# A hybrid decoder block: second selection over 64 sums with slot-innermost one-hots, another order in the attention loop, and weight loads issued a stage earlier

**Profiler page.** One profiled execution on the slowest core, in us unless ns is written; L12 is line 12 of the kernel. 1 busy time (PEld: TensorE's weight loads), 2 busy tenths in 40 slices (PEclk: granted clock), 3 DMA queues, 4 the chain that ended last, 5 costly groups with the idle time before them and its releaser, 6 DMA issues.

```text
span 3583.0 us, 51809 instructions; the slowest of 8 cores (3533.1 to 3583.0 us)
## 1 busy us (share of the span) xinstructions
PE 2698.2 (75%) x14984; PEld 1356.1 (38%) x14984; DVE 2336.1 (65%) x5884; ACT 1113.4 (31%) x1848; POOL 471.4 (13%) x442
## 2 busy tenths in 40 slices
PE   3523935654945434477889999999989999999998
PEld 1311413332424323333334444444444444444443
DVE  5665315553204999658999889998988987433333
ACT  4421214443114344412333323333333333211111
POOL 3323010000311222111111021011011101000000
PEclk8756968786978776689899999999999999999999
DMA  4258969423167554497656777666776766775663
GB/s 104 65 85 120 115 91 116 77 48 94 36 144 195 152 147 115 155 256 190 196 177 194 230 238 226 215 203 215 220 236 206 223 218 194 230 223 188 194 194 128
DMA packets 350111, 595.95 MB, mean 166 GB/s; under 512 B 34752, under 2 KB 180416, under 8 KB 335296
## 3 DMA queue, kind: packets, MB, share of 16 engines
q1 hardware_dynamic: 313712, 423.48, 38.1%
q0 software_dynamic: 36128, 169.16, 23.6%
HBM read 568.76 MB, written 185.07 MB: 210 GB/s over the span
## 4 chain that ended last, share of the span: by engine, by line
PE 40%; DVE 16%; issue 5%; DMA 5%; ACT 2%; SPq 2%; POOL 1%; DVEq 0%; ACTq 0%; POOLq 0%
PE P L1433 18%; PE P L1423 18%; PE P L1407 2%; DVE hbuf L1641 2%; DMA s_sb<-sd 1%; DMA Uall<-ub 1%; PE P L1375 1%; DVE hbuf L1623 1%; DVE two L1604 1%; DVE oh L1577 1%; DVE E L1604 1%; DVE trin L1591 1%; SPq L1276 1%; DMA two<-sk_b 1%; DVE E L1607 1%
## 5 line engine op out<-in xcount | busy, mean ns | idle before, releaser
L1433 PE MATMUL P<-hbuf 128*128 128x512 bf16 x4096 | 990.1, 385 | 90.7 <-DVE hbuf L1641 79.6
L1423 PE MATMUL P<-xgo,Uall 128*128 128x512 bf16 x4096 | 986.3, 384 | 43.7 <-DMA Uall<-ub 43.7
L1505 ACT ACTIVATE late<-P 128x512 bf16<-128x512 f32 x512 | 305.9, 598 | 1136.3 <-PE P L1423 1110.0
L1433 PEld LDWEIGHTS P<-hbuf 128*128 128x128 bf16 x4096 | 400.5, 99 | 604.1 <-issue 147.4
L1423 PEld LDWEIGHTS P<-xgo,Uall 128*128 128x128 bf16 x4096 | 396.2, 99 | 495.1 <-issue 72.2
L1623 DVE TENSOR_TENSOR hbuf<-late,wq 128x512 bf16<-128x512 bf16 x512 | 238.4, 466 | 301.6 <-ACT late L1505 297.8
L1641 DVE TENSOR_TENSOR hbuf<-P,hbuf 128x512 f32<-128x512 f32 x476 | 326.9, 687 | 114.2 <-PE P L1433 113.9
L1493 ACT CAST stg<-P 128x512 bf16<-128x512 f32 x512 | 275.7, 593 | 391.3 <-PE P L1407 390.4
L1309 POOL TENSOR_TENSOR oh<-oh,idxf 128x2048 bf16<-128x2048 bf16 x32 | 132.5, 4140 | 312.8 <-DVE oh L1574 271.3
L1318 POOL DMA_DIRECT2D mapd<-stg x64 | 36.0, 563 | 945.7 <-ACT stg L1493 945.4
L859 PE MATMUL P<-xnT,mix 128*128 128x512 bf16 x384 | 108.8, 434 | 56.7 <-POOL v_all L815 51.0
(11 more groups left out here) (228 smaller groups left out, 3527.7 us busy)
## 6 DMA issues: line engine op xcount, KB each, us to landing
Uall<-ub SPq DMA_DIRECT2D x512, 256.0 KB, 3.5
hbuf<-vb SPq DMA_DIRECT2D x512, 256.0 KB, 4.4
mapd<-stg POOLq DMA_DIRECT2D x64, 1024.0 KB, 6.0
wq<-mapd SPq DMA_DIRECT2D x64, 1024.0 KB, 7.4
ub<-peer_u POOLq DMA_DIRECT2D x32, 1024.0 KB, 11.6
vb<-peer_v POOLq DMA_DIRECT2D x32, 1024.0 KB, 12.2
sd<-Uall SPq DMA_DIRECT2D x16, 1024.0 KB, 7.3
s_sb<-sd SPq DMA_DIRECT2D x16, 1024.0 KB, 8.4
```

What stands on the lines that cost most here:

```text
L1423: ins = e.matmul(P[S % 2][:], lhsT=Ub[S % NU][:, k * 128:(k + 1) * 128], rhs=xg[g % 2][:, :, k, :], start=k == 0, stop=k == 7)
L1433: ins = e.matmul(P[2 + p.n % 2][:], lhsT=Wb[:, t % 16, (p.o // 2) * 128:(p.o // 2 + 1) * 128], rhs=Vb[:, t % 16, (p.o % 2) * 512:(p.o % 2 ...
L1505: e.activation(out=Ab[S % 3], in_=P[S % 2][:], func=AF.Gelu).then_inc(gel, 1)
```

**Old kernel.**

| what | before |
|---|---|
| timed runs | 3826.47 us median of 3 (3585.26 to 3863.34) |
| the profiled execution | 3584.61 us; span of its slowest core 3583.0 us |
| busy over the span | TensorE 75%, VectorE 65%, ScalarE 31%, GpSimd 13% |
| gated unit ends, attention starts | 470 us, 503 us; GpSimd's first instruction of attention waits 51.16 us for its own queue |
| attention steps | 529 to 862 us: 64 steps, 5.2 us each |
| VectorE in a full attention step | 1.29 us bias, 0.15 + 0.18 + 0.42 us normalising rows, 1.53 us scaling a projection |
| merge | first matmul about 885 us, last 1005 us |
| heads and first routing | 1005 to 1529 us |
| of these, 1160 to 1529 us (369 us) | VectorE busy 308.47 us, TensorE 163.47 us, granted clock 0.70 |
| main loop, 1529 to 3583 us; of it 2000 to 2600 us | TensorE busy 576.86 us, VectorE 552.51 us, granted clock 0.99 |

**Task.**

```python
def sliding_window_attention(q, k, v, q_norm_g, k_norm_g, rel_bias_table, sinks):
    q = rms_norm(q.reshape(bsz, seq, 4, 4, 64), q_norm_g)      # 16 heads, 4 key heads
    k = rms_norm(k.reshape(bsz, seq, 4, 64), k_norm_g)
    # blocks of 128 queries against the 256 keys of their own and the previous block
    scores = where(valid, einsum(q, k) * 0.125 + bias, NEG_INF)
    p = softmax(scores with one sink per head)
    return einsum(p, v)

h = h + (g_s5 * y_s5 + sigmoid(gate) * (y_attn @ w_attn)) @ w_out      # "merge", then "head"

def peer_mixer(xn, w_query, sub_keys, u_tab, v_tab):
    q = (xt @ w_query).reshape(t, 8, 2, 64)
    s = einsum('thkd,hknd->thkn', q, sub_keys)                 # two lists of 128 per head
    vals, idx = top_k(s, 16)
    cand = (vals[:, :, 0, :, None] + vals[:, :, 1, None, :]).reshape(t, 8, 256)
    best, pos = top_k(cand, 16)
    i1 = take_along_axis(idx[:, :, 0], pos // 16)              # slot -> first sub-key
    i2 = take_along_axis(idx[:, :, 1], pos % 16)               # slot -> second sub-key
    gate = softmax(best)
    # every token then meets its 8 * 16 experts i1 * 128 + i2 with weight gate
```

**Patch.**

1. Second selection: of the 256 sums of a head only 64 are made, in four rectangles of ranks (1 x 16, 3 x 8, 4 x 4, 8 x 1), by four GpSimd additions instead of one. A position among 64 is turned back into two ranks by fourteen small VectorE operations where there were five.
2. One-hots: laid out with the 16 slots innermost and the ranks outside them; the sum over ranks is made by halving additions over both one-hots together (8, 4, 2, 1) instead of two reductions.
3. Attention: in a step the scores and values now come first, then the mean square of the projection of the step before, the transposes, and this step's projection last. The start no longer waits for all memsets on every engine, and the first bias is masked on its own.
4. Loads: the mask goes in one stage earlier; the merge weights are cast into a layout by output column block, and the first two blocks of each are loaded during attention; the output and query weights are loaded during the merge, into the buffer that held the attention weights.

```diff
-                u, i = (B + 4) // 4, (B + 4) % 4
+                u, i = (B + 5) // 4, (B + 5) % 4
                 return (3 * u + i, u, i) if i < 3 and u < 16 else None
...
                     e.dma_start(out=esink[:], in_=sinks).then_inc(att_small, 16)
-                    for a in range(4):
-                        e.dma_start(out=BM[:, a, :], in_=bias_t[:, a, :]).then_inc(bias_in, 16)
+                    for a in range(1, 4):
+                        e.dma_start(out=BM[:, a, :], in_=bias_t[:, a, :]).then_inc(bias_in[1], 16)
+                    e.wait_ge(p_done, 40)
+                    e.wait_ge(wm_cast, 256)
+                    for i, src in ((0, wga_b), (1, wat_b)):
+                        for n in range(2):
+                            e.dma_start(out=wm[i][:, n, :, :], in_=src[n]).then_inc(wm_in, 16)
                     e.wait_ge(ao_out, NBK)
 
                 @block_.gpsimd
                 def _(e):
-                    e.dma_start(out=maskt[:], in_=mask_t).then_inc(mask_in, 16)
+                    e.memset(epsc[:], EPS).then_inc(pool_set, 1)
                     for i in range(2):
                         e.memset(qbd[i][:], 0.0).then_inc(pool_set, 1)
-                    e.memset(epsc[:], EPS).then_inc(pool_set, 1)
                     e.memset(v_all[:, :, :, 64:65], 1.0).then_inc(pool_set, 1)
-                    e.wait_ge(mask_in, 16)
-                    e.wait_ge(bias_in, 64)
                     for a in range(4):
-                        e.tensor_tensor(out=BM[:, a, :], in0=BM[:, a, :], in1=maskt[:], op=ALU.add).then_inc(bm_done, 1)
-                    for o, i in ((wga_b, w_in[:, 3072:4096]), (wat_b, w_attn), (wo_b, w_out), (wq_b, w_pq), (sk_b, skbd)):
+                        if a == 0:
+                            e.wait_ge(bias_in[0], 32)
+                        else:
+                            e.wait_ge(bias_in[1], 48)
+                        e.tensor_tensor(out=BM[:, a, :], in0=BM[:, a, :], in1=maskt, op=ALU.add).then_inc(bm_done, 1)
+                    for o, i in ((wga_b, w_in[:, 3072:4096]), (wat_b, w_attn)):
+                        for k in range(8):
+                            e.dma_start(out=o[:, :, k, :].rearrange("n p c -> p n c"),
+                                        in_=i[k * 128:(k + 1) * 128, :].rearrange("p (n c) -> p n c", n=8)).then_inc(wm_cast, 16)
+                    for o, i in ((wo_b, w_out), (wq_b, w_pq), (sk_b, skbd)):
                         e.dma_start(out=o, in_=i).then_inc(wcast, 16)
...
+                    for B in range(-5, NBK + 1):
+                        if 0 <= B + 1 < NBK:
+                            c, a, n = block(B + 1)
+                            if (B + 1) % 4 == 0:
+                                e.wait_ge(qk_out, outs(3 * ((B + 1) // 4 + 1)))
+                            if B + 1:
+                                e.wait_ge(sc_add, adds(B + 1))
+                            for kb in keys(B + 1):
+                                kb0 = (n - 1 + kb) * 128
+                                for j in range(2):
+                                    ins = e.matmul(P[kb][:, j * 256:(j + 1) * 256], lhsT=kT[:, a, kb0:kb0 + 128],
+                                                   rhs=qbd[(B + 1) // 4 % 2][:, j, (B + 1) % 4, :], start=True, stop=True)
+                            ins.then_inc(sc_mm, 1)
+                        if 0 <= B < NBK:
+                            c, a, n = block(B)
+                            e.wait_ge(p_done, B + 1)
+                            if B == 0:
+                                e.wait_ge(pool_set, 4)
+                            if B % 16 == 0:
+                                e.wait_ge(v_out, 2 * (c + 1))
+                            if B >= 2:
+                                e.wait_ge(ob_ok, B - 1)
+                            for hh in range(4):
+                                for kb in keys(B):
+                                    ins = e.matmul(P[4 + B % 2][:, hh * 65:(hh + 1) * 65], lhsT=PTs[B % 2][:, kb, hh * 128:(hh + 1) * 128],
+                                                   rhs=v_all[:, n - 1 + kb, a, :], start=kb == keys(B)[0], stop=kb == 1)
+                            ins.then_inc(av_mm, 1)
+                        it = item(B - 1)
+                        if it:
+                            m = it[0]
+                            e.wait_ge(qk_sq, m + 1)
+                            if m:
+                                e.wait_ge(rs_done, m)
+                            e.matmul(P[6][:], lhsT=blk1_bf[:], rhs=sq[m % 2][:], start=True, stop=True).then_inc(ms_mm, 1)
+                        if 0 <= B - 1:
+                            e.wait_ge(ob_ok, B)
+                            if B >= 2:
+                                e.wait_ge(ao_out, B - 1)
                             for j in range(2):
-                                ins = e.matmul(P[kb][:, j * 256:(j + 1) * 256], lhsT=kT[:, a, kb0:kb0 + 128],
-                                               rhs=qbd[B // 4 % 2][:, j, B % 4, :], start=True, stop=True)
-                        ins.then_inc(sc_mm, 1)
-
-                    for B in range(-4, NBK + 1):
+                                t0 = (B - 1) % 4 * 256 + j * 128
+                                ins = e.transpose(out=PT[:, t0:t0 + 128], in_=ob[(B - 1) % 2][:, j * 128:(j + 1) * 128], identity=id_bf[:])
+                            ins.then_inc(at_tr, 1)
                         it = item(B)
                         if it:
                             m, u, i = it
...
                             for k in range(8):
                                 ins = e.matmul(P[bank][:], lhsT=lhs[:, k, :], rhs=xnT[:, k, c * 512:(c + 1) * 512], start=k == 0, stop=k == 7)
                             ins.then_inc(qk_mm, 1)
...
+        wq = mix[:].rearrange("p k t -> p (k t)")[:, 0:8192].rearrange("p (k n) -> p k n", k=8)
+        xgo = mix[:].rearrange("p k t -> p (k t)")[:, 8192:16384]
+        w_o = xgo.rearrange("p (k n) -> p k n", k=8)
+        wo_in, wq_in = sem("w_o_in"), sem("wq_in")
         with contextlib.ExitStack() as sd:
...
-                    e.wait_ge(wcast, 80)
-                    load_rows(e, w_ga, wga_b.rearrange("(k p) n -> p k n", p=128), 8, wga_in)
-                    load_rows(e, w_at, wat_b.rearrange("(k p) n -> p k n", p=128), 8, wat_in)
+                    for n in range(2, 8):
+                        for i, src in ((0, wga_b), (1, wat_b)):
+                            e.dma_start(out=wmr[i][:, n - 2, :, :], in_=src[n]).then_inc(wmr_in[n > 3], 16)
+                    e.wait_ge(wcast, 48)
+                    load_rows(e, w_o, wo_b.rearrange("(k p) n -> p k n", p=128), 8, wo_in)
+                    load_rows(e, wq, wq_b.rearrange("(k p) n -> p k n", p=128), 8, wq_in)
...
+                    e.wait_ge(wm_in, 64)
                     for i in range(32):
                         n, c = i // 4, i % 4
                         cs_ = slice(c * 512, (c + 1) * 512)
                         if i >= 2:
                             e.wait_ge(mg_mul, i - 1)
+                        if i == 8:
+                            e.wait_ge(wmr_in[0], 64)
+                        if i == 16:
+                            e.wait_ge(wmr_in[1], 128)
+                        wga, wat = [wm[j][:, n, :, :] if n < 2 else wmr[j][:, n - 2, :, :] for j in range(2)]
                         for k in range(8):
-                            e.matmul(P[2 * (i % 2)][:], lhsT=w_ga[:, k, n * 128:(n + 1) * 128], rhs=xnT[:, k, cs_], start=k == 0, stop=k == 7)
+                            e.matmul(P[2 * (i % 2)][:], lhsT=wga[:, k, :], rhs=xnT[:, k, cs_], start=k == 0, stop=k == 7)
                         for k in range(8):
-                            ins = e.matmul(P[2 * (i % 2) + 1][:], lhsT=w_at[:, k, n * 128:(n + 1) * 128], rhs=aoT[:, k, cs_],
+                            ins = e.matmul(P[2 * (i % 2) + 1][:], lhsT=wat[:, k, :], rhs=aoT[:, k, cs_],
                                            start=k == 0, stop=k == 7)
...
-        cand = sbuf(s2, "cand", [128, 8, 256])
+
+
+        cand = sbuf(s2, "cand", [128, 8, 64])
...
+        ohs = sbuf(s2, "ohs", [128, 2, 8, 16, 16], BF16)
+        oh = [ohs[:, i, :, :, :] for i in range(2)]
+        rank = sbuf(s2, "rank", [128, 16, 16], BF16)
...
-                load_rows(e, w_o, wo_b.rearrange("(k p) n -> p k n", p=128), 8, wo_in)
                 for b in range(4):
                     e.dma_start(out=xe[b], in_=x[b * 128:(b + 1) * 128, :]).then_inc(xe_in[b], 16)
-                load_rows(e, wq, wq_b.rearrange("(k p) n -> p k n", p=128), 8, wq_in)
                 e.dma_start(out=two[:, 5120:7168], in_=sk_b).then_inc(sk_in, 16)
...
-                    e.tensor_tensor(out=cand[:].rearrange("p h (r c) -> p h r c", r=16),
-                                    in0=v3[:, :, 0, :].unsqueeze(3).to_broadcast([128, 8, 16, 16]),
-                                    in1=v3[:, :, 1, :].unsqueeze(2).to_broadcast([128, 8, 16, 16]), op=ALU.add).then_inc(cand_ok, 1)
```

(89 more changed lines are left out.)

92 lines of the change are left out of this document (37 added, 55 removed).

**Effect.** The edit saved 4.9% of the run time.

The changed kernel takes 3409.53 us (median of 4 runs, 3407.36 to 3661.78). The ratio to the kernel before is 0.951, 95% interval 0.9482 to 0.9538: faster by 4.9%, about 175 us of 3584. Runs in which one die ran at a lower clock are left out of this ratio on both sides, and that is why it is not the quotient of the medians.

A forecast was written before the change was run, and what follows sets the result against it. Before the main loop, chains and VectorE were taken to bound the kernel. Attention 35, merge 18, heads 33, routing ahead of the main loop 42 and in it 37 sum to 165 us off 3584.6: 3420 us, range 3350 to 3670.

The forecast's parts named there:

- attention: Attention loop and its start: 30 us from the waiting mean-square matmul, 5 us from starting without the memsets.
- the start of the heads: TensorE's waits for output weights (22.6 us) and the queue's last load (25.8 us): 33 us saved by loading a stage ahead.
- mechanism for attention: Attention: mean-square matmul waits 45.6 us for a square issued in the same step; scores and values placed between save 30 us.
- the earlier start: Start of attention: 5 us saved by starting without the memsets.
- VectorE's 3.6 us of work: Attention: VectorE's work in a step of 5.2 us, so not all of the step's slack can go.
- Stage starts: Merge and heads: loads made a stage ahead, except x rows and sub-keys, save 18 and 33 us.
- Routing: Selection and one-hots: 10 us per block on VectorE plus 2 us of waiting; 42 us before the main loop, 37 in it.
- the 2 us of waiting for the sums: Routing ahead of the main loop: 2 us less of VectorE's wait for the sums, added to 10 us per block.
- the shorter scans: Second selection: scans of 64 values take about 0.21 us instead of 0.413; 40 scans save 8 us per block.
- The small operations: Second selection, positions turned back into ranks: nine small added operations cost about 3 us per block.
- the two comparisons: One-hots on VectorE: comparisons of 3.67 and 2.28 us should come to under 3 us together.
- A slower kernel: End of attention: merge-weight casts in 256-byte pieces pile up table casts, 200 us lost, 3620 us; slower by over 2% 0.02.

**Why the prediction was right in its sum, and where its steps missed.**

The prediction said 3420 us, 165 us less; measured were 3409.53 us, 175 us less. That it came so close is partly luck: it had attention too small by some 25 us and the start of the heads too large by 17 us. Its mechanism for attention was wrong.

**The main cause.** Three parts carry the gain, each measured by putting it back alone in the changed kernel: routing (the 64 sums and the one-hots together) 81 us, the order of the attention loop 63 us, the early loads 43 us. Their sum, 187 us, is within the intervals (some 10 us each) of the 175 us measured, so they add up. Of routing, the slot-innermost one-hots with halving additions carry 78 us put back alone, the 64 sums about 10 us (two runs, no interval).

**Attention: mechanism wrong, size too small.** The prediction took the mean-square matmul's wait of 45.6 us for the square as the cost and expected 30 us from the scores and values placed between, and 5 us from the earlier start. The start came 5.8 us earlier on the slowest cores, but not in the median of the eight (497.8 and 497.7 us), and no run put it back alone, so these 5 us are not shown. The loop gave 57 us by the trace and 63 us by experiment, and not by that mechanism: with only ScalarE's order put back, while TensorE still ran the mean square a step late, attention took 360 us, as with the whole order put back, and the wait for squares was again 47.1 us. That wait was a consequence. The step was set by a circle of two engines: bias on VectorE (1.29 us), softmax exponential (1.06), logarithm (0.67) and exponential (0.63) on ScalarE, scaling on VectorE (1.53), then the next bias; the durations are 5.2 us of the 5.5 us from one bias to the next. The row that told of it was ScalarE's wait of 137.1 us, in 62 of 64 steps, for the biased scores. VectorE's 3.6 us of work, which the prediction used as a floor, was a right floor: steps with a projection now take 3.9 us or a little more. ScalarE's new order is shown to be needed; whether it suffices, with TensorE's order as before, was not run.

**Stage starts: right at the merge, too large at the heads.** Predicted were 18 us at the merge and 33 us at the heads, 51 us together; putting the loads back cost 43 us for both, and on the slowest cores 34 us of it show between attention and the first query. The merge's gap shrank by 17 us. The gap ahead of the heads shrank by 19 us, but the first query matmul still waited 30.3 us for the sub-keys, whose transfer took 39.7 us from its issue behind 2 MB of x rows and beside the casts of the expert tables; between the merge's end and the first query the trace shows about 16 us gained, not 33. Only four of the eight cores wait so long, the others under 3 us, but the slowest core sets the time. Whether the sub-keys ahead of the x rows would give more was not tried.

**Routing: right in size, wrong in its split.** Predicted were 42 us ahead of the main loop and 37 us in it, together 79; measured 81. (The 42 us count the 2 us of waiting for the sums once; once per block, with four blocks, would make 48.) By the trace it is 31 and 51 us between the two kernels, and 26 and 60 us between the changed kernel and the one with the old routing. In the main loop TensorE's waits for VectorE fell by 36 us between the two kernels, as forecast, and its busy time by 21 us for the same matmuls, at a granted clock of 0.98 instead of 0.97, which the prediction left out. The prediction gave 8 of 10 us per block to the shorter scans. They did come: 40 scans at 0.21 instead of 0.41 us, 128 us over 16 blocks. But with the 256 sums back, VectorE was 109.5 us busier and the kernel only 10 us slower. In the main loop of the kernel before, TensorE waited 98.6 us for VectorE, and 69 of these fell into the 12 stretches of the one-hots, from a block's first comparison to 4 us behind its last reduction (291 us together), 13 into the 36 us ahead of each, where the selections are. Scans are short, five to a step, so the sums that TensorE waits for slip in between; with the one-hots put back, VectorE spent 6.9 us on end in one step's routing in one block, standing still beside GpSimd included, and TensorE then waited 3.12 us; in the changed kernel it was 5.45 us and a wait of 0.56 us. A step of the main loop lasts 3.9 us (2002 us over 512). Of the 74 us that the main loop was longer with the one-hots back, 54.5 us were TensorE's waits for VectorE and 20 us its longer busy time at the lower clock.

**The small operations: mis-sized.** Nine more were priced at 3 us a block. All fourteen take 5.6 us where the five took 1.2, so 4.4 us. Nearly 2 of these are one operation of 0.28 us that stood still, 2.04 us in the mean, while GpSimd multiplied. This standing still is not new but moved: in the kernel before it fell on the second comparison, 4.35 us in the mean of all 16 blocks instead of 2.28. So the two comparisons saved 4.2 us a block where 3 were forecast, and the two misses cancel.

**A slower kernel** was to come, if at all, from a pile-up of casts behind the merge weights in 256-byte pieces. Packets under 512 B rose from 34752 to 51360 and the DMA share in attention from 0.52 to 0.74, but the gap behind attention is 5 us: the pieces had time.

**What to carry to other kernels.**

Look for the circle that returns to the same instruction one step later, and add up its durations; if the sum is near the step, as here with 5.2 of 5.5 us, look for an order that breaks the circle, and take the waits beside it for consequences until a run says otherwise. Price work on an engine off the critical path by the steps it lands in, not by its busy time: here 110 us more of VectorE's work, most of it scans spread over the steps, cost 10 us, and 79 us more of bunched one-hots cost 78 us, part of it through TensorE's lower granted clock. When a load is moved ahead, ask what lies last in the queue it leaves: the wait passes to that.

**What the runs showed of the hardware.**

A comparison of 2048 bf16 elements takes 2284 ns when the broadcast rank has its repeats along the innermost axis, and 1217 ns when both operands step by one there. The Trainium skill, "VectorE: DVE Perf Modes", section "Side-by-side: where the cycles go for N=2048 bf16", gives about 2293 and 1224 ns for one and two elements a cycle; the trace agrees with both. A reduction of 2048 elements took 2274 ns, the halving additions of 2048, 1024, 512 and 256 elements 1211, 692, 425 and 292 ns, for both one-hots at once.

VectorE stood still beside GpSimd's multiplication. The same operation of 128 elements takes 274 ns or 3126 ns (kernel after; ns are min, median, max), and its neighbour of the same form, which never meets a multiplication, 278 ns:

```profile
L1619 DVE SCALAR_TENSOR_TENSOR rt_<-rf,rt_ x16: 274/2820/3126, 1080.8 to 2805.3; 128x128 f32<-128x128 bf16 x16
```

```profile
L1620 DVE SCALAR_TENSOR_TENSOR rt_<-rf,rt_ x16: 276/278/285, 1083.2 to 2808.4; 128x128 f32<-128x128 bf16 x16
```

In the kernel before it was the second comparison that stood still, 5.5 us instead of 2.3:

```profile
L1577 DVE TENSOR_TENSOR oh<-iota_b,cf x16: 2276/5236/5556, 1176.8 to 2979.6; 128x2048 bf16<-128x2048 bf16 x16
```

In one block of the kernel with the old one-hots GpSimd's multiplication ran from 1998.35 to 2002.44 us, and this operation from 1999.05 to 2002.60 us, so VectorE got on when GpSimd was done; the sums of one operand from PSUM kept their 0.69 us. The Trainium skill, "SBUF — State Buffer", section "SBUF: two separate sides", says that the two engines share a pair of ports as an exclusive lock, that a VectorE operation with two SBUF inputs needs it against a GpSimd operation that reads SBUF, and that the later one blocks until the first is done; the trace agrees.
